# A decoder block on eight cores: order of the first projections, and a longer attention pipeline

## The diff under test

In unit 0 the weights of the keys and of the queries' groups 0, 1 and 2 are loaded ahead of x, and the value weights ahead of its last tile. A new function `together` computes those four groups of one tile of x side by side in four banks, one quarter of the contraction at a time, as each quarter of the tile lands; the values follow when all three tiles are through. SyncE loads the rotary tables and the sinks at once, and the other constants after the first tile of x. In both units the transposed probabilities are used one slot later: `split` belongs to step a - 4 (was a - 3) and `weighted` and `attn_out` to step a - 5 (was a - 4), with five buffers of probabilities (were four), four of transposed ones (were three), and one slot more in the stage.

```diff
-        prob = [za.get(BF16, [512]) for _ in range(4)]
-        probT = [za.get(BF16, [4, 128]) for _ in range(3)]
+        prob = [za.get(BF16, [512]) for _ in range(5)]
+        probT = [za.get(BF16, [4, 128]) for _ in range(4)]
...
+        TOGETHER = (("k", 0), ("q", 0), ("q", 1), ("q", 2))
+
         def first_order(u):
 
             if u == 0:
-                head = [("k", 0, 0), ("v", 0, 0), ("q", 0, 0), ("k", 0, 1), ("v", 0, 1), ("q", 0, 1), ("q", 1, 0), ("q", 1, 1),
-                        ("k", 0, 2), ("v", 0, 2), ("q", 0, 2), ("q", 1, 2)]
+                head = [TOGETHER[w] + (t,) for t in range(NT) for w in range(len(TOGETHER))] + [("v", 0, t) for t in range(NT)]
             else:
                 head = [(name, j, t) for t in range(NT) for name, j in (("k", 0), ("v", 0), ("q", 0))]
-            return head + [("q", j, t) for j in range(1 if u else 2, 8) for t in range(NT)]
+            return head + [("q", j, t) for j in range(1 if u else len(TOGETHER) - 1, 8) for t in range(NT)]
...
-            nslots = len(STEPS[u]) + 4
+            nslots = len(STEPS[u]) + 5
...
+            def together(t):
+
+                tiles_ = [(KT if name == "k" else QT)[0][t] for name, _ in TOGETHER]
+                keys = [(0, "k", t) if name == "k" else (0, "q", j, t) for name, j in TOGETHER]
+                bs = [begin(key) for key in keys]
+                for part in range(4):
+                    pe.wait_ge(x_in[t][part].s, x_in[t][part].at(0))
+                    for b, key, (t0, n) in zip(bs, keys, tiles_):
+                        w = weights(key[:-1])
+                        for kc in range(4 * part, 4 * part + 4):
+                            ins = pe.matmul(ps[:, b, 0:n], w[:, kc, :], columns(0, kc, t0, n), start=(kc == 0), stop=(kc == KC - 1))
+                        if part == 3:
+                            ins.then_inc(full[b], 1)
...
-                        if 0 <= a - 3 < ns and queries(STEPS[u][a - 3][1])[1] == 2:
-                            turned(u, a - 3)
+                        if 0 <= a - 4 < ns and queries(STEPS[u][a - 4][1])[1] == 2:
+                            turned(u, a - 4)
...
-                        if 0 <= a - 4 < ns:
-                            weighted(u, a - 4)
+                        if 0 <= a - 5 < ns:
+                            weighted(u, a - 5)
...
-                        if 0 <= a - 3 < ns:
-                            split(u, a - 3)
+                        if 0 <= a - 4 < ns:
+                            split(u, a - 4)
...
-            for t, weights_first in enumerate((1, 2, 1)):
-                for _ in range(weights_first):
+            for _ in TOGETHER:
+                load_next()
+            for t in range(NT):
+                if t == NT - 1:
                     load_next()
                 for i in range(4):
                     load_x(0, t, i)
...
-                else:
-                    for i in range(4):
-                        sp.wait_ge(x_in[0][i].s, x_in[0][i].at(0))
                 sp.dma_start(out=cosT[0:32, :], in_=cos_d[u]).then_inc(tab_in[0].s, tab_in[0].up(u))
                 sp.dma_start(out=sinT[32:64, :], in_=sin_d[u]).then_inc(tab_in[1].s, tab_in[1].up(u))
                 if u == 0:
-                    for k, (dst, src) in enumerate(((flag, flag_d), (scw, scw_d), (fcw, fcw_d), (sinkp, sink_d))):
+                    sp.dma_start(out=sinkp, in_=sink_d).then_inc(const_in[3].s, 16)
+                    for i in range(4):
+                        sp.wait_ge(x_in[0][i].s, x_in[0][i].at(0))
+                    for k, (dst, src) in enumerate(((flag, flag_d), (scw, scw_d), (fcw, fcw_d))):
                         sp.dma_start(out=dst, in_=src).then_inc(const_in[k].s, 16)
```

More of the change, by code:

```diff
@@ L273, in _build @@
         divided = signal("divided")
-        probT_in = [signal("probT_in%d" % i, 16) for i in range(3)]
+        probT_in = [signal("probT_in%d" % i, 16) for i in range(4)]
         ln_step = signal("ln_step")
@@ L455, in _build @@
                 place((u, "k"), win_d[0], [KC, 128], 1, (u, "k", len(KT[u]) - 1))
-                place((u, "v"), win_d[1], [KC, 128], 1, (u, "v", len(VG[u]) - 1))
             for j in range(1 if u else 0, 8):
+                if u == 0 and j == len(TOGETHER) - 1:
+                    place((u, "v"), win_d[1], [KC, 128], 1, (u, "v", len(VG[u]) - 1))
                 place((u, "q", j), win_d[2 + j], [KC, 128], 1, (u, "q", j, len(QT[u]) - 1))
@@ L564, in turned @@
                 for g in range(4):
-                    ins = pe.transpose(pT[:, g * nq:(g + 1) * nq], prob[s % 4][0:nq, g * 128:(g + 1) * 128], ident[0:nq, 0:nq])
+                    ins = pe.transpose(pT[:, g * nq:(g + 1) * nq], prob[s % 5][0:nq, g * 128:(g + 1) * 128], ident[0:nq, 0:nq])
                 ins.then_inc(full[b], 1)
@@ L609, in _ @@
                 for no, (kind, j, t) in enumerate(first_order(u)):
+                    if u == 0 and no < NT * len(TOGETHER):
+                        if no % len(TOGETHER) == 0:
+                            together(t)
+                        continue
                     among = LOW if u and no < 4 else ALL
@@ L727, in exps @@
                     b, cj = bs[g // 2], g % 2
-                    ins = act.activation(out=prob[s % 4][0:nq, g * 128:(g + 1) * 128], in_=ps[0:nq, b, cj * 128:(cj + 1) * 128],
+                    ins = act.activation(out=prob[s % 5][0:nq, g * 128:(g + 1) * 128], in_=ps[0:nq, b, cj * 128:(cj + 1) * 128],
                                          func=AF.Exp, bias=anegc[sl][0:nq, g:g + 1], scale=0.125, accum_out=arsum[sl][0:nq, g:g + 1])
@@ L828, in _ @@
                             exps(u, a)
-                        if 0 <= a - 4 < ns:
-                            attn_out(u, a - 4)
+                        if 0 <= a - 5 < ns:
+                            attn_out(u, a - 5)
                     elif kind == "C":
@@ L953, in split @@
                 else:
-                    dve.wait_ge(probT_in[s % 3].s, probT_in[s % 3].at((u, s)))
-                    pT = probT[s % 3]
+                    dve.wait_ge(probT_in[s % 4].s, probT_in[s % 4].at((u, s)))
+                    pT = probT[s % 4]
                 if s >= 2:
@@ L1212, in normalise @@
                 pool.wait_ge(attn_step.s, attn_step.at((u, s, "rden")))
-                ps_ = prob[s % 4][0:nq, :].rearrange("p (a b) -> p a b", a=4)
+                ps_ = prob[s % 5][0:nq, :].rearrange("p (a b) -> p a b", a=4)
                 pool.tensor_tensor(out=ps_, in0=ps_, in1=arden[s % 2][0:nq, :].unsqueeze(2).broadcast_to([nq, 4, 128]),
@@ L1322, in _ @@
                         sp.wait_ge(prob_ready.s, prob_ready.at((u, s)))
-                        sp.dma_start_transpose(out=probT[s % 3], in_=prob[s % 4]).then_inc(probT_in[s % 3].s, probT_in[s % 3].up((u, s)))
+                        sp.dma_start_transpose(out=probT[s % 4], in_=prob[s % 5]).then_inc(probT_in[s % 4].s, probT_in[s % 4].up((u, s)))
                 landed(sp, (u, "O", len(STEPS[u]) - 1))
```

## The computation

```python
p            = x @ W_in                      # columns: [q | k | v | B | C | h]
attn         = sliding_window_gqa(rope(q), rope(k), v, sinks)   # window 128, 16 query heads, 2 key heads
conv         = B * causal_depthwise_conv3(C * h)
x            = layer_norm(alpha * x + concat(attn, conv) @ W_out)
[a | g]      = causal_depthwise_conv3(x @ W_up)
x            = layer_norm(alpha * x + W_down(silu(a) * g))
# x: (2, 8192, 2048) float32; d_ff 5632; head_dim 64
```

## The kernel as it stood

| | us |
|---|---|
| median of 3 runs (lowest to highest) | 2828.11 (2689.7 to 3163.04) |
| profiled execution, own time | 2689.57 |
| its span, slowest core (all cores) | 2688.0 (2676.6 to 2688.0) |
| TensorE matmuls busy | 2633.3 (98%) |
| VectorE busy | 1490.0 (55%) |
| ScalarE busy | 769.6 (29%) |
| GpSimd busy | 544.1 (20%) |
| mean granted TensorE clock of the cores | 0.995 to 0.997 |

### One profiled run, no edit

The page is one execution under the profiler, slowest core; times in us unless marked ns, Lnnn a source line. Parts: engine busy times, 40 slices in busy tenths (PEclk is TensorE's granted clock), DMA queues, the critical chain, the costliest instruction groups (busy, mean ns, idle before and its releaser), DMA issues.

```text
span 2688.0 us, 47913 instructions; the slowest of 8 cores (2676.6 to 2688.0 us)
## 1 busy us (share of the span) xinstructions
PE 2633.3 (98%) x17632; PEld 1632.1 (61%) x17632; DVE 1490.0 (55%) x1961; ACT 769.6 (29%) x1783; POOL 544.1 (20%) x607
## 2 busy tenths in 40 slices
PE   6999999999999999999999999999999999999997
PEld 4665675664665566466756667566556646655653
DVE  1576558873454355345464773778535534543556
ACT  3654303330221022022276551143112202201224
POOL 2454300330100100010154451024111000001104
PEclk9999999999999999999999999999999999999999
DMA  9655653443543543354786547263354345435543
GB/s 161 128 89 66 120 133 64 80 95 73 93 73 55 102 77 59 75 95 80 131 219 119 89 80 179 49 116 68 86 107 73 59 76 94 69 65 95 89 76 126
DMA packets 100644, 254.17 MB, mean 95 GB/s; under 512 B 42178, under 2 KB 46402, under 8 KB 95426
## 3 DMA queue, kind: packets, MB, share of 16 engines
q0 software_dynamic: 50832, 199.95, 43.1%
q1 hardware_dynamic: 49588, 51.17, 6.8%
HBM read 425.85 MB, written 16.78 MB: 165 GB/s over the span
## 4 chain that ended last, share of the span: by engine, by line
PE 89%; DMA 4%; ACT 2%; issue 2%; DVE 2%; POOL 1%; DVEq 0%; SPq 0%; ACTq 0%; POOLq 0%
PE ps L531 45%; PE ps L702 17%; PE ps L539 11%; PE ps L668 8%; PE ps L692 5%; DMA arena<-arena 2%; ACT arena L717 1%; DMA arena<-w_up 1%; DMA arena<-sinks 1%; DMA arena<-x 1%; ACT arena L728 1%; PE ps L696 0%; PE ps L579 0%; PE ps L552 0%; PE ps L593 0%
## 5 line engine op out<-in xcount | busy, mean ns | idle before, releaser
L531 PE MATMUL ps<-arena 128*128 128x342 bf16 x8448 | 1229.3, 307 | 0.7 <-DMA arena<-w_up 0.5
L531 PEld LDWEIGHTS ps<-arena 128*128 128x128 bf16 x8448 | 815.6, 97 | 413.2 <-issue 2.9
L792 ACT ACTIVATE arena<-ps 128x342 f32<-128x342 f32 x528 | 236.7, 453 | 1174.8 <-PE ps L531 1174.5
L539 PE MATMUL ps<-arena 128*128 128x384 bf16 (+4 forms) x3168 | 482.4, 311 | 24.9 <-DMA arena<-x 21.9
L702 PE MATMUL ps<-arena 128*128 128x512 bf16 (+1 forms) x2288 | 467.0, 367 | 0.0
L539 PEld LDWEIGHTS ps<-arena 128*128 128x128 bf16 x3168 | 304.8, 98 | 186.2 <-issue 43.7
L1115 DVE TENSOR_SCALAR arena<-arena 128x1024 f32<-128x1024 f32 x176 | 132.2, 751 | 453.7 <-ACT arena L792 450.9
L702 PEld LDWEIGHTS ps<-arena 128*128 128x128 bf16 x2288 | 223.8, 98 | 241.8 <-issue 0.5
L1185 POOL DMA_DIRECT2D arena<-w_up x176 | 112.4, 644 | 924.1 <-PE ps L531 568.3
L668 PE MATMUL ps<-arena 128*128 128x256 bf16 (+3 forms) x1632 | 239.4, 308 | 0.7 <-ACT arena L782 0.5
L1118 DVE SCALAR_TENSOR_TENSOR arena<-arena 128x1024 f32<-128x1024 f32 x176 | 226.1, 1285 | 18.7 <-DVE arena L1115 0.5
(11 more groups left out here) (92 smaller groups left out, 1507.5 us busy)
## 6 DMA issues: line engine op xcount, KB each, us to landing
arena<-w_up POOLq DMA_DIRECT2D x176, 512.0 KB, 6.5
arena<-w_down POOLq DMA_DIRECT2D x64, 704.0 KB, 6.9
arena<-w_in POOLq DMA_DIRECT2D x68, 512.0 KB, 7.3
arena<-w_out POOLq DMA_DIRECT2D x16, 1024.0 KB, 9.7
out<-arena SPq DMA_DIRECT2D x15, 1024.0 KB, 4.3
arena<-xtm SPq DMA_DIRECT2D x6, 2048.0 KB, 34.5
arena<-ln SPq DMA_DIRECT2D x8, 1024.0 KB, 9.3
arena<-x POOLq DMA_DIRECT2D x16, 384.0 KB, 23.0
```

The lines of the kernel that those rows point to most:

```text
L531: ins = pe.matmul(ps[:, b, 0:n], w[:, kc, :], src[:, kc, t0:t0 + n], start=(kc == 0), stop=(kc == KC - 1))
L539: ins = pe.matmul(ps[:, b, 0:n], w[:, kc, :], columns(u, kc, t0, n), start=(kc == 0), stop=(kc == KC - 1))
L792: act.activation(out=ubuf[:, 2 * (ch % 2) + h, t0:t0 + n], in_=ps[:, b, 0:n], func=AF.Copy).then_inc(free[b], 1)
```

## Expected

Bound by arriving activations in the first 53 us, then by TensorE itself. Start 2.5, attention waits 6 and clock 1 sum to 9.5 us off 2689.6 us; predicted 2680 us, range 2670 to 2691.

## Timing with the edit

| | before | after |
|---|---|---|
| profiled execution, own time | 2689.57 us | 2681.16 us |
| its span, slowest core | 2688.0 us (core 5) | 2679.6 us (core 0) |
| its spans, all cores | 2676.6 to 2688.0 us | 2675.1 to 2679.6 us |
| granted clock of the cores | 0.995 to 0.997 | 0.997 to 0.998 |
| lowest time of 9 runs | 2687.75 us | 2679.69 us |

The kernel became faster by 0.36%, about 10 us.

The account below looks back on a forecast made before the run.

Parts of the forecast that it names:

- the end of the late waits: Attention of the first half: hiding the product's waits for divided probabilities gains 6 us, and the clock 1 us or so more.
- The start: Before the attention: x ends at about 56 us, four groups and values finish at 68 us, not 70.5; gain 2.5 us.
- the 21.9 us of waits for x: First 53 us: TensorE waits behind arriving activations; this hole of 21.9 us limits what the start can win.
- The wait of 1.27 us for a bank: Start: with the tables loaded earlier, rotation no longer lags behind and this wait should go.
- the step that failed first: Attention of the first half: four waits for divided probabilities cost 7.0 us between 200 and 300 us, the longest 3.6 us.
- the step that failed second: Attention of the first half: granted clock was 0.97; with the holes closed, 1 us or so more comes back.
- the step that failed third: Attention of the first half: one slot more should hide nearly all of the 7.0 us of waits, 6 us.
- The slower side: Values at 91 ns, x 3 us later still, start loses 5 us, attention waits only move: 2694 us; over 2% slower 0.02.

## Review

### Why the prediction was right in its time, and wrong in three of its steps

The forecast was 2680 us with a range of 2670 to 2691 us, and the profiled execution took 2681.16 us. The main cause of the gain is twofold, and a run of each part alone measured it. With the new start alone the slowest core took 5.5 us less (2683.8 against 2689.3 us, ratio 0.9979). With the new attention pipeline alone it took 6 us less (2683.8 against 2689.8 us) in seven of eight executions; the eighth, of 2704 us, makes the interval of the ratio reach 1.0004. The mean core gained only 1.7 us by the pipeline: it works by making the slow cores like the others. Together they gave about 10 us (2679.3 us). The size came out partly by luck: the forecast put the end of the late waits at 7 us, where it was worth 10.8 us of the slowest core's attention stage, and left out 3.4 us that the stage lost, and these two nearly cancel.

**The start: somewhat small, and by another way than waiting.** The forecast was 2.5 us: activations end about 3 us later, at 56 us, because one more weight goes ahead of them, but only a quarter of four groups and the values (9.5 us) are then left. It took the 21.9 us of waits for x as what could be won. TensorE in fact stood idle somewhat longer before the first scores (median over the cores 26.1 us, against 24.5 us), and was busy for 79.4 us up to there, against 84.4 us, with the same matmuls: the new order replaces short bursts between waits, many of them at 1.2 GHz (four matmuls in 1.44 us in place of 0.81 us), by long runs at full clock. Measured, the values took 9.1 us, and the first attention scores came 3.3 us earlier (median over the cores 108.55 before, 105.2 us after); in the timed executions the mean core gained 5.3 us by the start alone, of which some 2 us have no row that explains them. The arrival of x was put somewhat late: the 53 us for its end before the change were read from matmuls that waited for a bank and not for x, and after the change a wait for the last quarter alone, seen on one core, ended at 54.6 us and not at 56. The wait of 1.27 us for a bank, forecast to go, went. The load of the values' weights ahead of the last tile was priced as 3 us of later activations. Not priced was what the hole does: TensorE is idle for 1.2 to 3.7 us, and on four of the eight cores it then runs at 1.2 GHz for a while (0.32 us for a matmul of 384 columns). With these weights loaded behind the activations, the four cores that ran at full clock reached their first scores at 101.6 to 103.3 us, against 103.7 to 108.1 us, and the kernel took 2678.9 us against 2681.2 us (the intervals of the two ratios overlap).

**Attention, the step that failed first: whose wait it is.** The prediction took the 7.0 us of waits on the slowest core for a property of the kernel. They are a property of that core in that execution: the other seven waited 0.6 to 6.7 us, and the stage took anything from 197.6 to 207.7 us. Every core has late transposing DMAs (up to 9.7 to 11.5 us from issue to landing, median 4.2 to 4.9 us); which core loses by them changes from one execution to the next, and the kernel's time is that of the unluckiest. After the change the stage takes 200.3 or 200.4 us on all eight, which is 7.3 us less on the slowest core and 2.7 us more on the luckiest. A row from the slowest core could give the size only because the time is the maximum over the cores.

**Attention, the step that failed second: the clock was put too low.** The forecast was 6 us of waits and 1 us of clock. The slowest core's stage was busy for 197.1 us where that of the core with the fewest waits was busy for 193.6 us with the same matmuls: 3.5 us of lower clock behind the waits (32 matmuls took 6.22 us in place of 4.55 us after one of them). With the slots in their old places and the later use, the slowest stage of 207.7 us became 196.9 us, a gain of 10.8 us and not of 7. The 7.3 us of the change as made agree with the forecast 7 only because the next step took 3.4 us away.

**Attention, the step that failed third: nothing was given back.** The forecast counted no price for one slot more. But the stage's slots are spread evenly over its convolution work, so 41 of them stand closer than 40, and TensorE comes to some scores before ScalarE has read the last ones from the same banks: that wait went from 2.0 to 2.8 us to 5.0 to 5.2 us. With the later use, but the slots in their old places, the stage took 196.9 us on every core and the kernel 2677.4 to 2678.7 us; so the closer slots cost 3.4 us of stage, and about 3 us of the kernel's time. They also brought waits of 1.1 or 1.2 us for the divided probabilities into the attention of the second half on every core, where the kernel before had none; with the old places there were none.

**What hides the late transposes.** The forecast gave all of it to the later use. The later use is indeed enough by itself: with the slots in their old places, transposes landed up to 13.5 us after issue and no product with the values waited for them. But one empty slot more, with nothing used later, also left only 0 to 1.0 us of such waits in the first half, and the kernel took 2686.8 us, by one execution. It is no cure to rely on: in the second half the same run waited 4.6 us on one core. In the change as made the two overlap, and the closer slots are what had the price. Why slots in other places make the transposes of the first half less late (at most 7.9 to 9.1 us) was not isolated: that weight loads on the same DMA engines hold them up fits the trace of before (between 195 and 207 us the DMA share was 0.75 on the late core and 0.49 on one that did not wait), but no run took the weight loads away.

**The slower side.** The danger named was values at 91 ns a matmul, x later still, and waits that only move; that would have been 2694 us. The values ran at 57 ns (9.1 us for 160), and of the moved waits the one of the scores appeared (5 us), and 1.1 us in the second half.

### What to carry to other kernels

On several cores, read a wait on all of them before pricing its removal: a wait that differs from core to core counts with its worst case in the time, and a fixed cost put in its place counts on every core. When a pipeline gets one stage deeper, look at whether the added slot also moves the others; depth and spacing are two changes, and here the depth was worth 10.8 us of the stage on the worst core and the spacing cost 3.4 us on every core. A hole costs more than its length where the clock falls behind it, so compare an engine's busy time for the same work as well as its waits. A load put ahead of a stream that an engine is keeping pace with can leave a hole as long as the load (here 1.2 to 3.7 us), and the clock may fall behind it; put it behind the stream if the engine needs it only then.

### What the runs showed of the hardware

- A small SBUF to SBUF transposing DMA took 2.3 us from issue to landing at best, 4.3 us in the median, and up to 11.5 us before the change (13.5 us in one run), in a stage in which weights of 512 KB are loaded beside it.
- Two cores with the same instructions, within 0.4 us of each other at 195 us, saw the same transpose come in at least 2.5 us apart (at 201.1 us, and by 198.2 us).
- The clock fell after some holes in TensorE's work and not after others of the same length. Ahead of the third tile the holes of 2.77, 3.27, 3.36 and 3.71 us on four cores were followed by matmuls at 1.2 GHz for a while (12.1 to 13.2 us for 64), those of 1.23, 1.93, 2.86 and 3.08 us on the other four were not (10.7 or 10.8 us for 64).
- All eight cores, 98% busy with matmuls, were granted 0.997 to 0.998 of full clock in the profiled execution after the change. The Trainium skill, "TensorE: Matmul & The Clock Gate", section "Seeing it yourself", says to budget 1.95 GHz for sustained dense matmul on all cores on the default power profile; this execution does not agree, and the measurement decides.
